# A hybrid decoder layer on eight cores: squares added in pairs ahead of the norm sums, second buffers for the recurrence, half of the first tokens loaded by SyncE, and new orders of issue

### What does this kernel compute?

```python
def rmsnorm(x, g):
    xf = x.astype(jnp.float32)
    y = xf * lax.rsqrt(jnp.mean(xf * xf, axis=-1, keepdims=True) + EPS)
    return (y * g.astype(jnp.float32)).astype(x.dtype)
...
def rg_lru(x, h0, w_a, b_a, w_x, b_x, lam):
    ...
    r = jax.nn.sigmoid(einsum(xh, w_a) + b_a); i = jax.nn.sigmoid(einsum(xh, w_x) + b_x)
    log_a = -LRU_C * r * jax.nn.softplus(-lam)
    a = jnp.exp(log_a)
    u = jnp.sqrt(-jnp.expm1(2.0 * log_a)) * (i * x)
    # h[t] = a[t] * h[t-1] + u[t], by an associative scan over positions
...
def decoder_layer(x, conv4_buf, lru_h0, conv31_buf, mem_k, mem_v, p):
    x = x + 0.5 * rmsnorm(swiglu(rmsnorm(x, g_ff1_pre), ...), g_ff1_post)
    mix = token_mixer(rmsnorm(x, g_mix_pre), ...)     # RG-LRU and a width-31 convolution side by side
    x = x + rmsnorm(mix, g_mix_post)
    x = x + rmsnorm(memory_attention(rmsnorm(x, g_mem_pre), ...), g_mem_post)
    x = x + 0.5 * rmsnorm(swiglu(rmsnorm(x, g_ff2_pre), ...), g_ff2_post)
```

### What does the change do?

Four things are changed. VectorE adds each pair of squared chunks in place in bf16 (new streams `j` and `k`), and `presum` issues 4 matmuls for 8; there are 24 norms of this kind (3 passes, 4 stages, 2 sets). The recurrence's four temporaries get two buffers, taken in turn by chunks: the second ones lie in `big`, whose chunks 8 to 15 the mixer's other half writes later (a new wait on `ylru` of chunk 6 stands ahead of that), and in `TX` itself for set b of pass 1. SyncE issues the loads of the first two quarters of set a's first tokens, and its later constants wait for set b's first tokens. The orders of issue of all engines and the bank turns are new strings.

```diff
 BANK_TURNS = (
...
 TURNS = {
...
+        def mix_temps(rows, spare):
+            m = Half()
+            m.tg, m.xc = rows[:, 0, :], rows[:, 6, :]
+            m.gl = [rows[:, 7, :], rows[:, 5, :]]
+            m.hs, m.u, m.a, m.s = [[spare[:, i, :], rows[:, 1 + i, :]] for i in range(4)]
+            return m
...
-            g.tg, g.hs, g.u, g.a, g.s, g.xc = [g.TX[:, i, :] for i in (0, 1, 2, 3, 4, 6)]
-            g.r32 = g.hs
-            g.gl = [g.TX[:, 7, :], g.TX[:, 5, :]]
+            spare = flat(g.big[:])[:, 8 * W:16 * W].bitcast(F32).rearrange("p (c n) -> p c n", c=4)
+            g.mix = [mix_temps(g.TX, spare) for si in range(PASSES)]
+            if sid == "b":
+                narrow = flat(g.TX[:]).rearrange("p (c n) -> p c n", c=12)
+                g.mix[S_OUT] = mix_temps(narrow, narrow[:, 8:12, :])
...
-                for d in range(8):
+                for d in range(0, 8, 2):
                     if d:
                         yield
-                    pe.wait_ge(*act_norm("sq", si, tag, g.sid, d))
-                    ins = pe.matmul(ps[g.stat][:, :n], ones[:, :], g.hT[:, d, :n], start=(d == 0), stop=(d == 7))
+                    pe.wait_ge(*dve_norm("sq2", si, tag, g.sid, d))
+                    ins = pe.matmul(ps[g.stat][:, :n], ones[:, :], g.hT[:, d, :n], start=(d == 0), stop=(d == 6))
...
-                if c:
-                    act.wait_ge(*dve_mix("ylru", si, sid, c - 1))
+                if c >= 2:
+                    act.wait_ge(*dve_mix("ylru", si, sid, c - 2))
...
+                    if d == 0 and (si, sid) != (S_OUT, "b"):
+                        act.wait_ge(*dve_mix("ylru", si, sid, 6))
                     act.wait_ge(*pe_mix("back", si, sid, d))
...
-                if c:
-                    dve.wait_ge(*dve_mix("u2", si, sid, c - 1))
+                if c >= 2:
+                    dve.wait_ge(*dve_mix("u2", si, sid, c - 2))
...
+            def pairs(g):
+                for si in range(PASSES):
+                    for tag in TAGS:
+                        n = n_in(g.sid, si, tag)
+                        for d in range(0, 8, 2):
+                            yield
+                            dve.wait_ge(*act_norm("sq", si, tag, g.sid, d + 1))
+                            dve.tensor_tensor(out=g.hT[:, d, :n], in0=g.hT[:, d, :n], in1=g.hT[:, d + 1, :n], op=ALU.add).then_inc(
+                                *dve_norm.up("sq2", si, tag, g.sid, d))
...
                 if n == 0:
-                    first_x(HA)
+                    first_x(HA, (2, 3))
                 if n == 1:
-                    first_x(HB)
+                    first_x(HB, range(4))
...
             sp.dma_start(out=vecs[:].rearrange("p v c -> p (v c)"), in_=vecs_d).then_inc(*in_vecs.up("vecs"))
+            at, n = X_BLOCK["a", 0]
+            for q in range(2):
+                sp.dma_start(out=flat(HA.TX[:])[:, 2 * q * W:2 * (q + 1) * W], in_=x_in[:, at + 2 * q * n:at + 2 * (q + 1) * n]).then_inc(
+                    *in_x0["a", q].up(0))
+            sp.wait_ge(*in_x0["b", 3](0))
             sp.dma_start(out=phased[:].rearrange("p v c g -> p (v c g)"), in_=phased_d).then_inc(*in_phased.up("phased"))
```

More of the change, by code:

```diff
@@ L28 @@
 BANK_TURNS = (
[L29 to L36, removed]
@@ L37 @@
-    "413201535401341245013215302145103120453102451034503145032323232323214505035320530521430521430521430521432014501342150325410325410325410325"
-    "41205430154213054213054213502413052413504213054523452103504235104521345240234150341250423514205142350142351042351435043251403251403")
+    "012345021453024531024343510423510423150251041304253024135215034531024234234523124154105404230542320435023145023421345213405213405051320435"
+    "423442034102025340215214035423150421521405435243105143024302501325431423203145031240340513251032350142504312504313131313125045340543053041"
@@ new lines @@
+    "253041253041253041254305124305124305124305142305213401523401245301254012432150234102413054132104532014502104521042152410543154301254012405"
+    "231430254312434320452105130405132053420531425032540321432543241324105340153403541053452101403520301423104510434251042123501235401352402150"
+    "342135041235045214350402041204315043150431254035102450215323150231402103521041234142031054310432104105421305243524301250142534142105231450"
+    "235104513450123452435013540123030303030305412305430543054123054123054123054123401250312435012435012435012435012435240314053201453201453201"
@@ new lines @@
+    "542301543201452302021414531304120451320241502121234343510423105143250142501342503425021345201345201345023154023154023145201351452014325014"
+    "323025351343423014253045312312104321540215304213451021023145023145023145021432510451435432450130215342150414301435042315241541320135230412"
+    "312314154201302102405120513240132513402534102302350142350353535353514203201230130215430215430215430215431504250431025412541230541230541230"
+    "54310521405342105342105342103542105342015324031450235014250134250413042130423054132541532401532342051231402515354024135241035241035")
@@ L58 @@
     "tensor": turns(
[L59 to L66, removed]
@@ L67 @@
-        "3bab2ab24"),
-    "scalar": turns(
[L69 to L77, removed]
@@ L78 @@
-    "vector": turns(
[L79 to L88, removed]
@@ new lines @@
+        "a4b2ab2a3b4ab5ab5a2ba5b2aba4bmba2b3ab4ma2bamam2baba2mam2b2ab2a4bmb2a4ma3ba3b3a5babama3ba2babam2a2bab7ab2a3b4a2ba13b2ab2a7b14ab3a2b2aba2b3a"
+        "b4ab2a5ba2b4abababa2baba2b3a5b4a2b5a2b3a5bab6a3b3a18ba4b4abab2a2bab2ab2ab2ab9a4b4a7b4a11b11asb2a2b5sb8saba2ba3bsasbsa3sas2as2asa2sab3a4sb3"
+        "a2basa5basb3a5bab2sb2ab2a4b3absba3b3ab2sba4b3ab3a2bsa5babsb2a2b2ab4a3sb2ababsa2b5absb3abab7sab4aba6b4asab7sb3a4b6a5b4a2sa4b2a2b3a3b2a2ba2b"
+        "a3sa2b2a2ba4baba2b2a3ba5b2sba2b2a2b2a4sa8sa2b2ab7ab2a3b5a3ba7ba2b2aba4b2ab3ab2ab2abab5a4b5ab3a4b4ab2a4ba4ba2ba4b10a2b4a6b4a7b6a3b6a3ba2ba1"
@@ new lines @@
+        "2ba12b2ab17a4b7a2ba23ba2bababa7b2ab24ab4a3b6a3ba8ba3bab2a6bab2a2b3a2b2ab3aba4bababa2b3a2b6a2b3ababababa3bab3ab5a4bab2a2ba3bab2ab6a2ba2b6a3"
+        "ba10baba2b2a6ba2bab3abab4a4b3a2b2a2b7a3b2a3b8a2b4ababa3ba2ba7bab3ab2abab7ababa2b4a2ba9ba4b3a8b9ab2ab5ababa5b5abab6a4ba2b4aba2b3a3b4a3b3a3b"
+        "a3b2ab3ab2a4ba2b3ab5a4ba19b2a2b5ab2abab2ab2ab7ab2a3b4aba8bab3a17baba8bab23abab3a2b6a4ba8bab2a2ba7bab2a3b4a3b3ab2a3b7ab3ab2a5bab8a2b2ab2a6b"
+        "a5b5a4bab7ab27"),
+    "scalar": turns(
+        "a10b8ib2a2b4ab2ab2a3m3bam5amb3amb2am3a3mbmbambaba5mba2b2a3m2ba4babma4ba2bmaba3bab2ab2a2beb4cbcbeba2bcbe2gc3bcgc2b2cafbd2abfdhd2ef2aebcdhdb"
+        "cd3cgf2ad2cdcdedbcabcachec2f2bd2ge2dcbagcacdhdcf2ce2dbdbgac2dcdf2dc2ahd2b2d3e2gchf2cbad2cdgcdcedec3f2c2dada4ha5had3aba2b2ababab2ab4a3b4a3b"
+        "a5ba2b6aba2bababab4a8ba2b10sb2ab7sa3bsa2sbsa2sa6b2asa7ba2b5sa2b3a2b7a2ba2bsbabababab3asba2b2a4b4asb2a2bab2absb3ab4ab5ab5ababsba3ba3baba2b2"
+        "a4sb2ab2a4b2ab2a5basba2b2a4b2a4ba2bsa4ba6bab2a5ba2b3ab3ab3abab4eb2ecabc4b2e2acfcadfb2dgcd2ecedf2chdbdbhcacacdgfcfdcd2e2bgacbdahc2dcecdedcg"
+        "cfa2fbd2bdcdgcdcf2d2bdhe2d2acabc2f2cgcbe2hac3hgc2dedebc3dgfcdhdcfdadbdfafdad3a2ha7b2a2bda2d2a5b8a4ba2ba3bab9a3ba2b3a15b2ababa6babab4abab13"
+        "a8b10a2b2ab3ab2a3b3a2b2ababa2b2aba3b4a2ba2b3aba2b5a4ba2ba4b2a7bab3ab3a3b4a2b4ab2a4b2aba2b3ab2aba2b2ab4abab2aba4b3a5ba4b3a3ba4b3ab2abab3eab"
+        "2eb2ac2gcb2e2c3bc2ababc2f2abd2bd2e2dcac2gf2db2d2cedecdf2d2hbgachcbadcfc2dfde2gd2cb2hcga2cdfdchdcdfe2b2d2cgca2cd2fc2fbd2ebaec3de2gcdcdc3gfc"
+        "fcbd3af2dadad2a4ha3hahdadhda2ba2b4abab4aba2b2a4b2a4ba2b5abab2a3bab2ab2a3b2a15b2a3ba3b2ab2a2b13a4ba2b7ab2abab3ab2a2b2a2b2a2bababa3b2ab6aba2"
+        "ba2b2ab2abab2aba4b3ab2a2b16"),
@@ new lines @@
+    "vector": turns(
+        "jej3a4k2a2ka2kb7ab2ab3a2b3a2b2abam7ambab2ambm2a2bmababmamba2mamba4bibma2mba9majabab2ajbj2a5mba3b2a3b2eb4a2b2k2ebkaekcae2ceb4ab4ce2c2fbc2af"
+        "befb2c2gbafdbafabdfbfd3cfe2gef2edh2fgb2dbdgcfdcedf2bdadacec2agdbefdebc2dfca2hc2edghbfaedfgbebefhc2gadedacdegac2f3bhdgbfe2dhbc2edfd2hafdc2h"
+        "dafbe3cabdfed2bf2hcg2decdgfgcfcabdcdc2a2fhcdcaca16dah3b3d2bdb2adab3ab7ab2ab2aba4baba4bjaj3b2a3ba2ba3b9k4b8a4b2sb6a3sasabs2a10ja5j2bjbsba8b"
+        "3sb5kba2b2kbk2abab5a2b2ababab2s2b2a2b3a4ba2sb4ea3b2a2sb4ab3ab5ab4ab4kb2kak2sab3ab5a5b2aba3j4b2a8b2sb2a3ba2bsb2a4ba3bababa3ba3sba2ba2ba4ba6"
+        "ja4jbj2baba3ba4b3sab5aebabkb2ak2ekeab3aeb5a2bce2cab2ecfecfbfecbfbfbcacfd2bad3fbfefcfec2hefbda2c2gbhfde2afgfdcbcdeadfce2dehgabc2dacge3acdcd"
+        "bdg2hfcfhbgbd2cbfaed3fabcdfdfcfgcdeahdfe3bcghcdbac3egehecf2acgegcfbch2afcedgb2cf2chdgfa2dadfcdaca2cd2afh2ba5da7habab4d3babad2ab2ada2db3ab7"
+        "ab2a7jaj3b2a2baba5b8kb3a2bkaka5ka2bab3ab4a10b2ab2jb4j2aja2bababa4b8kaba2b3a2bak3b4ab2abab2abab2aba2bab3a2baba2b2aba2b6aba3ba5ja4jbajabja2b"
+        "a3bab2a2b3aba2b2abakb2kbak2bab2ab2abebab2a2b2ab3abab2abab2a2bab2ab2aba2b2ab2a8ba2jbjaja2b2ja3b2a5ba2b4akebabkb2ebak2e2cea2ecfb4e2b4ac3b2cf"
```

(57 more changed lines are left out.)

### What does the profiler show before the change?

One profiled execution on the slowest core, in us unless ns is written; L12 is line 12 of the kernel. 1 busy time (PEld: TensorE's weight loads), 2 busy tenths in 40 slices (PEclk: granted clock), 3 DMA queues, 4 the chain that ended last, 5 costly groups with the idle time before them and its releaser, 6 DMA issues.

```text
span 1819.7 us, 41699 instructions; the slowest of 8 cores (1810.3 to 1819.7 us)
## 1 busy us (share of the span) xinstructions
PE 1740.2 (96%) x14653; PEld 1135.0 (62%) x14657; DVE 897.0 (49%) x2156; ACT 929.2 (51%) x1819; POOL 225.0 (12%) x429
## 2 busy tenths in 40 slices
PE   6999999889899999999989999999999998999998
PEld 3665666655567776677756666666666665556666
DVE  3221667976542162157876641152127689764115
ACT  3321657876543352267977731252136788773113
POOL 2010111101111111012100001010010210000100
PEclk9999999999899999999999999999999998999999
DMA  9997889947999999689975857386665996543751
GB/s 184 179 152 119 130 129 150 143 67 117 181 169 171 167 192 166 108 128 158 169 128 94 168 93 119 64 158 124 101 99 92 157 162 113 94 80 50 120 90 71
DMA packets 70938, 234.60 MB, mean 129 GB/s; under 512 B 8528, under 2 KB 14800, under 8 KB 69968
## 3 DMA queue, kind: packets, MB, share of 16 engines
q0 software_dynamic: 60688, 211.38, 72.5%
q1 hardware_dynamic: 10048, 20.54, 3.8%
HBM read 428.16 MB, written 13.38 MB: 243 GB/s over the span
## 4 chain that ended last, share of the span: by engine, by line
PE 85%; DVE 5%; issue 4%; DMA 3%; ACT 3%; POOL 0%; DVEq 0%; ACTq 0%; POOLq 0%
PE ps L454 53%; PE ps L532 16%; PE ps L636 4%; PE ps L593 3%; PE ps L480 2%; PE ps L497 1%; PE ps L580 1%; PE ps L463 1%; DMA ring<-wgu 1%; DMA ring<-taps 1%; DMA TX_b<-x_in 1%; PE ps L569 1%; PE ps L610 1%; PE ps L677 1%; PE ps L598 0%
## 5 line engine op out<-in xcount | busy, mean ns | idle before, releaser
L454 PE MATMUL ps<-yg_a,ring 128*128 128x384 bf16 x2976 | 516.8, 326 | 0.7 <-DMA ring<-wgu 0.7
L454 PE MATMUL ps<-yg_b,ring 128*128 128x384 bf16 (+1 forms) x2976 | 463.8, 309 | 0.4 <-ACT TX_a L927 0.4
L454 PEld LDWEIGHTS ps<-yg_a,ring 128*128 128x128 bf16 x2976 | 289.3, 98 | 187.9 <-issue 3.6
L454 PEld LDWEIGHTS ps<-yg_b,ring 128*128 128x128 bf16 x2976 | 290.4, 98 | 145.2 <-issue 3.7
L1168 DVE TENSOR_TENSOR big_b<-Cp_b,ps 128x384 bf16<-128x384 f32 (+1 forms) x132 | 66.1, 507 | 258.3 <-PE ps L454 165.9
L1168 DVE TENSOR_TENSOR big_a<-Cp_a,ps 128x384 bf16<-128x384 f32 x132 | 71.8, 551 | 225.3 <-PE ps L454 189.5
L532 PE MATMUL ps<-big_a,ring 128*128 128x384 bf16 x1056 | 179.2, 326 | 0.0
L890 ACT ACTIVATE Cp_a<-ps 128x384 f32<-128x384 f32 x132 | 63.7, 489 | 225.6 <-PE ps L454 202.7
L199 ACT ACT_TABLE_LOAD x135 | 173.2, 1283 | 3.4 <-PEq L254 1.1
L890 ACT ACTIVATE Cp_b<-ps 128x384 f32<-128x384 f32 (+1 forms) x132 | 58.9, 454 | 213.6 <-PE ps L454 188.7
L532 PEld LDWEIGHTS ps<-big_a,ring 128*128 128x128 bf16 x1056 | 103.0, 98 | 66.3
(11 more groups left out here) (296 smaller groups left out, 2395.7 us busy)
## 6 DMA issues: line engine op xcount, KB each, us to landing
ring<-wgu POOLq DMA_DIRECT2D x132, 512.0 KB, 11.5
ring<-wd POOLq DMA_DIRECT2D x66, 512.0 KB, 8.1
ring<-win POOLq DMA_DIRECT2D x48, 512.0 KB, 9.5
ring<-taps POOLq DMA_DIRECT2D x48, 512.0 KB, 13.0
ring<-wout POOLq DMA_DIRECT2D x24, 512.0 KB, 11.4
ring<-kTs POOLq DMA_DIRECT2D x16, 512.0 KB, 12.5
ring<-vs POOLq DMA_DIRECT2D x16, 512.0 KB, 11.9
ring<-taps POOLq DMA_DIRECT2D x24, 256.0 KB, 9.8
```

Of the source, the lines that this page charges most:

```text
L454: ins = pe.matmul(out, l, m, start=(k == 0), stop=(k == n - 1))
```

### How fast was the old version?

| | |
|---|---|
| time, median of 3 runs | 1821.07 us (1820.81 to 1966.98) |
| profiled execution | 1821.25 us, span of its slowest core 1819.7 us |
| spans of the cores | 1810.3 to 1819.7 us |
| TensorE matmul busy | 1740.2 us, 96% of the span, 14653 matmuls |
| VectorE busy | 897.0 us, 49% |
| ScalarE busy | 929.2 us, 51% |
| granted TensorE clock, mean by core | 0.982 to 0.987 |
| DMA | 234.60 MB, mean 129 GB/s |

### What did the forecast say?

The prediction took TensorE to bound the kernel, its matmuls busy for 96% of the span. It summed 1821 - 13 (norm sums) - 8 (mixer) - 1 (start) + 2 (additions) = 1801 us, put at 1800, range 1784 to 1814.

### Faster or slower?

About level: a run takes 0.4% less time than it did.

| | before | changed |
|---|---|---|
| time, median | 1820.94 us (6 runs, 1818.17 to 1966.98) | 1812.97 us (6 runs, 1811.34 to 1975.79) |
| ratio to the kernel before, 95% interval | | 0.996 (0.9946 to 0.9975) |
| profiled execution, its slowest core's span | 1821.25, 1819.7 us | 1813.53, 1812.0 us |
| spans of the cores | 1810.3 to 1819.7 us | 1796.1 to 1812.0 us |

The account below looks back on a forecast made before the run.

Parts of the forecast that it names:

- the dropped matmuls: Norm sums: dropping 96 of 192 ones-matmuls at about 0.165 us each gives about 16 us, taken as 13 us.
- the mixer: Mixer stages: second buffers and new turns loosen the order and give back 8 of some 45 us of TensorE idle time.
- what it took off: Norm sums: 16 us lowered to 13 us, since fewer matmuls give nothing where they stand alone after waits for squares.
- there ScalarE's squares set the pace: Ones-matmuls with 21.9 us of idle time before them: ScalarE's squares set the pace, so fewer matmuls give nothing.
- The charge for the additions: Norms: 96 VectorE additions of at most 0.55 us, up to 53 us of work, and one longer step per norm cost 2 us.
- the strongest way to a slower kernel: Where VectorE is full: additions and chunk 6's new wait return as some 35 us of TensorE idle time, 1840 us; slower by over 2% 0.03.
- The start: At 10 to 20 us, TensorE idle for 5.7 us: an earlier issue of loads by SyncE gives perhaps 1 us.

### Why the forecast of 21 us was too large: the dropped matmuls gave 5 us and not 11, and the mixer gave nothing

The main cause of the outcome is this. The change gains 8 us, about 5.3 of them from the 96 dropped ones-matmuls and about 2 from all the rest, where the forecast had counted on 11 us from the dropped matmuls with their additions and on 9 from the rest. With the pair additions undone and all else of the change left in, the kernel took 1818.6 us, 0.9989 of the kernel before (0.9979 to 0.9999), against 0.996 (0.9946 to 0.9975) with them. From these intervals the 5.3 us is an estimate between 2 and 8 us.

**The dropped matmuls: right in kind, too large in size.** The prediction priced them at 16 us by the pace of matmuls that follow one another, took 3 off for those that stand in waits, charged 2 for the additions, and came to 11. The failing term is what it took off. Between the changed kernel without and with its pairs, on the slowest core of each profile, the busy time of the ones-matmuls fell by 17.3 us (43.1 to 25.8), so the price was fair. But the idle time ahead of them rose by 6.0 us (17.5 to 23.5), twice the 3 us; the busy time of all other matmuls rose by 5.1 us, since TensorE's whole busy time fell by only 12.2 us (1739.4 to 1727.2); and the idle time elsewhere rose by 1.4 us. For these last two the prediction had no term. What is left is 4.8 us of span (1816.8 to 1812.0).

The waits are not spread over the norms either, as the prediction had it ("there ScalarE's squares set the pace"). In the kernel without pairs all 17.5 us stand in 3 of the 24 norms: 13.4 us in the first two of the kernel, 8.1 of them one wait for the first square, whose tokens are still being loaded, and 4.1 us in one norm behind the attention of the first pass. There the squares start 0.93 us apart, though one takes ScalarE 0.52 us: each waits for VectorE to finish its chunk of x. So a ones-matmul stands alone between two squares there, and with half of them dropped the last square comes no sooner. In the changed kernel it is 16.1 us in the first two norms, 6.6 us in that third one and 0.7 us in all others. The kernel before had 14.6 of its 21.9 us in the first two norms and 4.2 us in the third.

Why the other matmuls took longer wasn't isolated, but the granted clock goes with it. Its mean over all cores, in the runs behind the ratios, is 0.986 for the kernel before and for the changed kernel with 8 ones-matmuls, 0.985 for the changed kernel, and 0.984 for the two kernels with 4 ones-matmuls and the additions left out or set aside. A difference of 0.002 of 1815 us is some 4 us of full clock, an estimate of what this can have cost at most. And part of the loss is the slowest core's alone: on the mean of the eight cores in the same two profiles the other matmuls rose by 2.3 us, the idle time ahead of the ones-matmuls by 5.8 us, and the span fell by 7.3 us (1812.6 to 1805.3).

**The charge for the additions: neither confirmed nor refuted.** 27 us of new work on VectorE were charged 2 us, and the strongest way to a slower kernel, 1840 us, was built on them. With the additions left out altogether, and TensorE waiting for the squares alone, the ratio was 0.9962 (0.9948 to 0.9976); with them on VectorE but out of the chain from squares to sum it was 0.9969 (0.9957 to 0.9981); with them in the chain 0.996. In the changed kernel's orders they cost nothing that can be measured, and a cost of 2 us would not be seen. They were shorter than priced, 0.354 us and not up to 0.55. By the Trainium skill, "VectorE: DVE Perf Modes", section "What auto-detection actually checks", an addition of two tensors runs at double rate when every tensor is 16-bit and dense. This trace agrees: an estimate from that page's clock of 0.96 GHz (its section "Specifications") makes the difference for 384 columns 192 cycles, 200 ns, and the rows show 552 less 354, 198 ns.

**The mixer: the step failed.** The prediction gave back 8 us of the mixer's idle time to second buffers and new orders. It had itself read VectorE at 18.6 and ScalarE at 17.9 of 20 us there, and that no work was taken from them, and still hoped. With the second buffers alone on the kernel before the ratio was 1.0003 (0.9993 to 1.0013), nothing, and buffers, orders and SyncE's loads together gave 2 us. Even these came from the norms: ahead of the 192 ones-matmuls TensorE was idle for 17.5 us in place of 21.9, while its idle time everywhere else was 59.9 us in place of 57.6. In the changed kernel TensorE is still idle for 5.8 of 20 us in the same stretch, at the same clock of 0.83. Shortening one VectorE instruction did not free it either: with the layer norm's mean subtraction shrunk from 0.55 to 0.18 us in 48 instructions, 15 us of VectorE's work, the time fell by 0.1% (0.998 to 1.0001), and in the stretch from 350 to 380 us TensorE waited 2.6 us, not 0.6, for ScalarE's activations behind it. What exactly would shorten that end, with both engines near full, stays open.

**The start: nothing for 1 us.** The tokens did land earlier. Set a's first square starts at 7.2 us and not at 8.0, and set b's at 15.3 and not at 17.7. But in the chain that ended last the first gate matmul is at 18.85 us, where it had been at 18.82. In the kernel before the chain of waits ran through the loads of set b's tokens. In the changed kernel TensorE still has ones-matmuls of set b ahead of set a's first gate, and these now wait 4.0 us for an addition that VectorE does at 17.55 us, behind its normed chunks of set a. The earlier loads were lost in that order.

**The new orders.** Their part by themselves wasn't isolated: no run has the new orders with the old buffers. With the pairs put by hand into the old orders the kernel took 1846 us, 24 us more than before, with 43 us of waiting ahead of the ones-matmuls. Part of that is the hand's placing (7.6 us in one wait at the start). Whether the rest is the old orders or other places that the hand chose stays open.

### What carries over to other kernels?

Before pricing a dropped matmul, list TensorE's waits by stretch and not in one sum: here 12 of the 96 dropped matmuls stood in the three norms with nearly all the waiting, and 84 among other matmuls. In the first kind the feeder sets the pace, and it was not the engine that the sum names: in one of the three norms the squares of 0.52 us came 0.93 us apart, behind VectorE, and in the other two they waited for the loads of the first tokens. Expect even packed matmuls to give back less than their pace: 5.1 us of 17.3 came back as longer times of other matmuls on the slowest core. Idle time of TensorE beside two other engines near full was not freed by second buffers here: ask first which instruction would be gone, and then which engine comes next. In a kernel whose orders are fixed ahead, a new instruction's place is part of its cost.

### What did the runs show that was not expected?

- VectorE took 27 us more work in a kernel in which it had seemed full in some stretches, at no cost above the noise of some 4 us.
- The granted clock is low in stretches where TensorE is often idle, and such stretches did not get better: it is 0.83 in 350 to 370 before and after, and 0.86 in 900 to 950 after 0.93. Part of what the dropped matmuls gained may be paid there; that wasn't isolated.
- The slowest core hides part of a gain: in the two profiled executions the median core of the two dies went from 1813.8 and 1818.9 us to 1805.0 and 1806.3, 9 and 13 us, and the slowest core from 1819.7 to 1812.0, 8 us, since the spread of the cores grew from 9 to 16 us.
